# First layer of a hybrid decoder step: projection units reordered, recurrent gate and decay rows moved beside them, head norms in three column parts

**Profile.** How to read it: one execution, slowest core, us unless ns; L and a number is a source line. 1 busy time by engine, 2 the same in 40 slices (tenths; PEclk the granted TensorE clock), 3 DMA queues, 4 the chain that set the end, 5 groups by cost and what they waited for, 6 DMA issues and landing times.

```text
span 3304.2 us, 43492 instructions
## 1 busy us (share of the span) xinstructions
PE 2951.3 (89%) x17384; PEld 2735.9 (83%) x17393; DVE 1370.7 (41%) x1840; ACT 739.0 (22%) x1142; POOL 922.7 (28%) x561
## 2 busy tenths in 40 slices
...
DMA packets 237219, 152.86 MB, mean 46 GB/s; under 512 B 21244, under 2 KB 232885, under 8 KB 236170
## 3 DMA queue, kind: packets, MB, share of 16 engines
...
...
## 4 chain that ended last, share of the span: by engine, by line
PE 70%; DVE 10%; ACT 6%; issue 1%; DMA 0%; ACTq 0%; DVEq 0%
PE ps L1431 52%; ACT junk L896 3%; PE ps L787 2%; PE ps L718 2%; PE ps L751 2%; PE ps L1571 1%; PE ps L1556 1%; PE ps L1480 1%; PE ps L1575 1%; DVE hl L2403 1%; PE ps L820 1%; PE ps L1471 1%; DVE mx L1167 1%; DVE cnt L1122 1%; PE ps L745 1%
## 5 line engine op out<-in xcount | busy, mean ns | idle before, releaser
L1326 POOL TENSOR_TENSOR w_hi<-w_raw,ones 128x512 fp32r<-128x512 f32 (+1 forms) x250 | 370.3, 1481 | 2013.2 <-PE ps L1431 1885.3
L1431 PE MATMUL ps<-xh,w_hi 128*128 128x352 f32 x2928 | 639.7, 327 | 62.7 <-DVE xl L2354 20.7
L1431 PE MATMUL ps<-xh,w_lo 128*128 128x352 f32 x2928 | 635.1, 324 | 0.0
L1431 PE MATMUL ps<-xl,w_hi 128*128 128x352 f32 x2928 | 635.1, 325 | 0.0
L1431 PEld LDWEIGHTS ps<-xh,w_hi 128*128 128x128 f32 x2928 | 503.3, 191 | 67.7 <-issue 62.0
L1431 PEld LDWEIGHTS ps<-xh,w_lo 128*128 128x128 f32 x2928 | 506.7, 189 | 0.0
L1431 PEld LDWEIGHTS ps<-xl,w_hi 128*128 128x128 f32 x2928 | 501.6, 189 | 0.0
L1329 POOL TENSOR_TENSOR w_lo<-w_raw,w_hi 128x512 fp32r<-128x512 f32 (+1 forms) x250 | 481.6, 1927 | 19.6
L2419 DVE TENSOR_TENSOR x<-x,ps 128x1056 f32<-128x1056 f32 x128 | 160.6, 1254 | 502.0 <-PE ps L1431 502.0
L1995 ACT ACTIVATE hs<-hu 128x1056 f32<-128x1056 f32 x64 | 69.6, 1088 | 1253.5 <-DVE hu L2395 1253.5
L1431 PE MATMUL ps<-hh,w_hi 128*128 128x352 f32 x1536 | 333.2, 325 | 13.7 <-DVE hl L2403 13.7
(11 more groups left out here) (374 smaller groups left out, 3010.9 us busy)
## 6 DMA issues: line engine op xcount, KB each, us to landing
...
w_raw<-in_w_down SPq DMA_DIRECT2D x128, 256.0 KB, 2.8
...
x_spill<-x ACTq DMA_DIRECT2D x2, 4224.0 KB, 12.6
...
```

What stands on the lines that cost most here:

```text
L1326: pool.tensor_tensor(w_hi[:, j % 2, 0:n], w_raw[:, j % 2, 0:n], ones[:, 0:1].to_broadcast([P, n]), ALU.mult).then_inc(w_hi_done, 1)
L1431: mm = pe.matmul(ps[:, 3 * (j % 2) + t, 0:n], w[:, j % 2, k * P:(k + 1) * P], r[:, k, c0:c0 + n], start=(k == 0 and p == 0), stop=(k == kt ...
```

**Starting point.**

| what | us |
|---|---|
| median of 3 runs | 3305.92 |
| the profiled execution's own time | 3305.79 |
| its span in the trace | 3304.2 |
| first layer up to the end of the projection (PE) | 0 to 345.3 |
| recurrent stage, decay rows | 345.3 to 424.7 |
| first head norms | 424.7 to 478.9 |
| chunks of the delta rule and sample states | 478.9 to 740.0 |
| second head norms up to the output projection's input | 740.0 to 780.4 |
| rest (output projection, MLP, second layer, MLP) | 780.4 to 3304.2 |

**Task.**

```python
p = xn @ w_in                       # 25 units of 128 columns (the last one narrow: b_raw, a_raw)
u = p[..., :CONV_CH]                # 16 units: 4 recurrent (rg), then q, k, v with 4 each
gate = ...; z = ...                 # 4 units each
uc = causal_dwconv(u, w_conv)       # 4 taps
# recurrent gate, channel by channel
xr = uc[..., :D_RNN] + b_conv
r, ig = sigmoid(blocks(xr) @ wa + ba), sigmoid(blocks(xr) @ wx + bx)
a = exp(-8 * r * softplus(-lam));  b = xr * ig * sqrt(1 - a*a)
h[t] = a[t] * h[t-1] + b[t];       rg_y = h * gelu(gate)
# decay rows
beta = sigmoid(b_raw);             g = -exp(a_log) * softplus(a_raw + dt_bias)
# gated delta: l2norm(q), l2norm(k) over the 128 channels of a head, chunks of 128 tokens
o, S_T = gated_delta(q, k, v, g, beta, S0)
o = rmsnorm(o, dn_w) * silu(z);    y = concat([rg_y, o]) @ w_out
```

**Modification.** The units are computed in the order of the table `REC`: unit 4 to 7 is now the gate (columns 16 to 19), units 8 to 15 are the q and k heads, 16 (`J_ROWS`) the narrow rows, 17 to 20 the v heads, 21 (`J_Z`) to 24 z. All loops over units are written out. The work of the recurrent stage is put between: PE issues the products with `wax` in pieces of 352 columns inside units 4, 5, 8 and 10 (`gate_sums`, through banks 6 and 7), ACT and DVE take the channel groups two at a time, with two sets of `r_t`, `i_t`, `a_t` in place of four. Tails are transposed after units 22 and 23. `wax` is loaded at the program's start, ahead of the weights. Some barriers go. The head norms have their root, reciprocal and scaling per column part, broadcasts through five banks; Silu(z) moves into the projection; in batch 1 the four products with z follow all scalings. In the second layer one semaphore (`pages_in`) is merged into another (`acst_in`).

```diff
...
-        r_t = at("r_t", [P, RT, TOK], F32, G0)
-        i_t = at("i_t", [P, RT, TOK], F32, G0 + 4 * ROW)
-        a_t = at("a_t", [P, RT, TOK], F32, G0 + 8 * ROW)
+        r_t, i_t, a_t = ([at(f"{n}{b}", [P, TOK], F32, M0 + (row + k) * ROW) for b, row in enumerate((12, 8))]
+                         for k, n in enumerate(("r_t", "i_t", "a_t")))
+        REC = [0, 1, 2, 3, 16, 17, 18, 19, 4, 5, 6, 7, 8, 9, 10, 11, 24, 12, 13, 14, 15, 20, 21, 22, 23]
+        J_ROWS, J_Z = 16, 21
...
+            for j in range(U_REC_IN):
+                if j == J_ROWS:
+                    extra[j % 2] += 1
+                split(KT, extra[j % 2])(j, 0)
+                if j == J_ROWS + 2:
+                    pool.wait_ge(S["rg_gated"], RT)
+                    own.did(pool.memset(rows[:, :], 0.0))
+            own.wait()
...
+            def gate_sums(m):
+                def between(k):
+                    if k % 2 == 0 or k > 5:
+                        return
+                    pe.wait_ge(S["xr_r"], m + 1)
+                    pe.wait_ge(S["gate_w"], 64)
+                    for p in (k - 1, k):
+                        g, (c0, w) = p // 3, CUTS352[p % 3]
+                        n = 6 * m + p
+                        if n >= 2:
+                            pe.wait_ge(S["ri_read"], n - 1)
+                        pe.matmul(ps[:, 6 + n % 2, 0:w], wax[:, g, m, :], xr[:, m, c0:c0 + w], start=True, stop=True)\
+                            .then_inc(S["ri_mm"], 1)
+                return between
+
...
+            for j in range(1, U_REC_IN):
+                if j == 4:
+                    unit(KT, xh, xl, CUTS352, None, gate_sums(0))(j, 0)
+                elif j == 5:
+                    unit(KT, xh, xl, CUTS352, None, gate_sums(1))(j, 0)
+                elif j == 8:
+                    pe.wait_ge(S["rg_done"], 1)
+                    unit(KT, xh, xl, CUTS352, None, gate_sums(2))(j, 0)
+                elif j == 10:
+                    pe.wait_ge(S["rg_done"], 2)
+                    unit(KT, xh, xl, CUTS352, None, gate_sums(3))(j, 0)
+                else:
+                    unit(KT, xh, xl, CUTS352)(j, 0)
+                if j == J_Z + 1:
+                    pe.wait_ge(S["uc0"], CT + 1)
+                    pe.wait_ge(S["ri_read"], 6 * RT)
+                    conv_tails(0)
+                    conv_tails(1)
+                if j == J_Z + 2:
+                    conv_tails(2)
+                    conv_tails(3)
+            pe.wait_ge(S["tail_sb"], 3)
...
             def head_norms(batch, n0, rows_of):
 
-                for n, r in enumerate(rows_of):
-                    pe.wait_ge(S["cn_sq"], n0 + n + 1)
-                    for t, (c0, w) in enumerate(CUTS352):
+                for t, (c0, w) in enumerate(CUTS352):
+                    for n, r in enumerate(rows_of):
+                        if t == 0:
+                            pe.wait_ge(S["cn_sq"], n0 + n + 1)
                         mm = pe.matmul(ps[0:NR, t, 0:w], cst[:, C_STRIP, 64 - r:64 - r + NR], sq8[:, n, c0:c0 + w],
                                        start=n == 0, stop=n == len(rows_of) - 1)
-                mm.then_inc(S["cn_mm"], 1)
-                pe.wait_ge(S["cn_rec"], batch + 1)
-                for n, r in enumerate(rows_of):
-                    if n >= 2:
-                        pe.wait_ge(S["cn_out"], n0 + n - 1)
-                    sel = C_SELB + r if r < DN_H else C_SELG + r - 32
-                    for t, (c0, w) in enumerate(CUTS352):
-                        mm = pe.matmul(ps[:, 3 * (n % 2) + t, 0:w], cst[0:NR, sel, :], norm_rows[:, c0:c0 + w],
-                                       start=True, stop=True)
-                    mm.then_inc(S["cn_bc"], 1)
+                    mm.then_inc(S["cn_mm"], 1)
+                for t, (c0, w) in enumerate(CUTS352):
+                    pe.wait_ge(S["cn_rec"], 3 * batch + t + 1)
+                    for n, r in enumerate(rows_of):
+                        q = 3 * n0 + t * len(rows_of) + n
+                        if q >= 5:
+                            pe.wait_ge(S["cn_out"], q - 4)
+                        sel = C_SELB + r if r < DN_H else C_SELG + r - 32
+                        pe.matmul(ps[:, 3 + q % 5, 0:w], cst[0:NR, sel, :], norm_rows[:, c0:c0 + w], start=True, stop=True)\
+                            .then_inc(S["cn_bc"], 1)
 
             pe.wait_ge(S["gate_w"], 96)
             head_norms(0, 0, (0, 1, 2, 3, 32, 33, 34, 35))
...
+            for j in range(RT):
+                rg_unit(j)
+            sigmoids(0)
+            sigmoids(1)
+            decays(0)
+            decays(1)
+            root(0)
+            root(1)
+            gelu(0)
+            gelu(1)
+            gelu(2)
+            gelu(3)
+            sigmoids(2)
+            conv_unit(8, 4)
+            qkv_out(4)
+            conv_unit(9, 5)
+            decays(2)
+            qkv_out(5)
+            sigmoids(3)
+            conv_unit(10, 6)
+            decays(3)
+            qkv_out(6)
+            conv_unit(11, 7)
+            root(2)
+            qkv_out(7)
+            conv_unit(12, 8)
+            root(3)
+            qkv_out(8)
+            for u in range(9, 12):
+                conv_unit(u + 4, u)
...
+            act.dma_start(cst[:, :, :], A["dn_cst"]).then_inc(S["gate_w"], 16)
+            conv_unit(17, 12)
+            qkv_out(12)
 
...
+            conv_unit(18, 13)
+            qkv_out(13)
+            act.wait_ge(S["rows_b"], 1)
+            act.activation(rows[0:DN_H, :], rows_raw[0:DN_H, :], ACT.Sigmoid).then_inc(S["rows_exp"], 1)
+            conv_unit(19, 14)
+            qkv_out(14)
+            own.did(act.activation(rows[64:64 + DN_H, :], rows[64:64 + DN_H, :], ACT.Exp))
+            conv_unit(20, 15)
+            qkv_out(15)
+            for m in range(DN_H):
+                act.wait_ge(set_free, J_Z + m + 3)
+                act.activation(qkvz[:, 12 + m, :], qkvz[:, 12 + m, :], ACT.Silu).then_inc(S["silu_z"], 1)
+                if m == 2:
+                    for k in range(2):
+                        act.wait_ge(S["tail_mm"], k + 1)
+                        act.activation(tail_rows[:, k * 512:(k + 1) * 512], ps[0:3 + DEC_BATCH * 3, 6 + k % 2, :], ACT.Copy)\
+                            .then_inc(S["tail_sb"], 1)
+            for k in range(2, 4):
+                act.wait_ge(S["tail_mm"], k + 1)
+                act.activation(tail_rows[:, k * 512:(k + 1) * 512], ps[0:3 + DEC_BATCH * 3, 6 + k % 2, :], ACT.Copy)\
+                    .then_inc(S["tail_sb"], 1)
...
+            for j in range(RT):
+                conv_evict(j, j)
+                conv_sum(j)
+            plain_unit(4, gate[:, 0, :])
+            plain_unit(5, gate[:, 1, :])
+            rg_inputs(0)
+            plain_unit(6, gate[:, 2, :])
+            rg_inputs(1)
+            rg_scan(0)
+            plain_unit(7, gate[:, 3, :])
+            rg_scan(1)
+            conv_evict(8, 4)
+            rg_gate(0)
+            conv_sum(4)
+            conv_evict(9, 5)
+            rg_gate(1)
+            conv_sum(5)
+            rg_inputs(2)
+            conv_evict(10, 6)
+            conv_sum(6)
+            rg_inputs(3)
+            conv_evict(11, 7)
+            conv_sum(7)
+            rg_scan(2)
+            conv_evict(12, 8)
+            conv_sum(8)
+            rg_scan(3)
+            conv_evict(13, 9)
+            rg_gate(2)
+            conv_sum(9)
+            conv_evict(14, 10)
+            rg_gate(3)
...
+            def head_norms(batch, n0, tiles, factors):
+                for t, (c0, w) in enumerate(CUTS352):
+                    dve.wait_ge(S["cn_sqrt"], 3 * batch + t + 1)
+                    dve.reciprocal(norm_rows[:, c0:c0 + w], norm_rows[:, c0:c0 + w]).then_inc(S["cn_rec"], 1)
+                for t, (c0, w) in enumerate(CUTS352):
+                    for n, tile in enumerate(tiles):
+                        q = 3 * n0 + t * len(tiles) + n
+                        dve.wait_ge(S["cn_bc"], q + 1)
+                        dst = tile[:, c0:c0 + w]
+                        dve.scalar_tensor_tensor(dst, dst, factors[n], ps[:, 3 + q % 5, 0:w], ALU.mult, ALU.mult)\
+                            .then_inc(S["cn_out"], 1)
+
...
-            for n in range(8, 12):
-                dve.wait_ge(S["silu_z"], n - 7)
-                head_scale(n, n % 2, qkvz[:, n - 8, :], prm[:, R_DN:R_DN + 1])
-                dve.wait_ge(S["cn_out"], n + 1)
-                own.did(dve.tensor_tensor(qkvz[:, n + 4, :], qkvz[:, n - 8, :], qkvz[:, n + 4, :], ALU.mult))
+            head_norms(1, 8, [qkvz[:, n, :] for n in range(DN_H)], [prm[:, R_DN:R_DN + 1]] * DN_H)
+            dve.wait_ge(S["cn_out"], 36)
+            for n in range(DN_H):
+                dve.wait_ge(S["silu_z"], n + 1)
+                own.did(dve.tensor_tensor(qkvz[:, 12 + n, :], qkvz[:, n, :], qkvz[:, 12 + n, :], ALU.mult))
...
```

(3 more changed lines are left out.)

349 lines of the change are left out of this document (159 added, 190 removed).

**After the run.** Run time went down by 1.5%.

| | before | after |
|---|---|---|
| median, us | 3306.24 (4 runs, 3305.18 to 3308.79) | 3255.15 (4 runs, 3252.45 to 3256.82) |
| ratio | | 0.9845, 95% interval 0.9833 to 0.9858 |
| the profiled execution (its span) | 3305.79 (3304.2) | 3254.98 (3253.2) |

A forecast was written before the change was run, and what follows sets the result against it. PE bounds the projection, a serial ACT-to-DVE chain the stage before the norms, PE with ACT and DVE ahead the norms. Gains 31.4 + 10.0 + 12.1 = 53.5 from 3305.8 give 3252.3 us; range 3233 to 3274.

The forecast's parts named there:

- A, products and tails among the units: In the first projection's PE queue: 24 products with `wax` add 14.0 us, 16 tail transposes 2.1.
- A, wait in unit 4: PE waits 12 us for ACT's first sigmoid, which stands behind `xr` of all four units; bounds 10 and 15.
- A, wait in unit 10: PE's second pair of products waits 5 us for a sigmoid of group 3 on ACT; bounds 0 and 8.
- wait ahead of unit 24: Tail transposes 2 and 3 wait 3 us for ACT's tail copies, which stand behind the third Silu(z).
- its slack over units 8 to 15: In the projection, DVE's convolution and recurrent work in these units needs 85 of 105 us, so costs nothing.
- A, clock: PE's half clock after waits costs 2 us in unit 4, 2 in units 10 and 24 together; bounds 0 and 7.
- B: First head norms take 44.1 us instead of 54.1, gain 10.0; broadcasts 26.7 after 1.8 saved at full clock.
- Rival B: Head norms' broadcasts all run at full clock, 14.0 us for 26.7 and 7.0 for 12.6; 3234 us, chance 12%.
- C: Second head norms gain 12.1 us: Silu(z) 5.3, root and reciprocal 8.0, clock 1.8, less 3.0 for products with z.
- C (no waits): Rival: in the projection PE doesn't wait in units 4 and 10, 12 + 5 + 4 us less; 3231, chance 8%.
- D (DVE late in units 8 to 15): Rival: in the projection POOL slows DVE's two-input operations, DVE needs 127 us for 105; 22 more, 3274, chance 14%.
- E (clock low in the units with products): Rival: the clock falls in projection units 4, 5, 8 and 10, which hold `wax` products; 69 us more, 3321, chance 3%.

The follow-up runs named there:

- xr3_later: The changed kernel, with ACT taking the sigmoids of channel group 0 before it writes `xr` of group 3; 3245.8 us.
- tails_before_silu: The changed kernel, with ACT making the first two tail copies before the third Silu(z) instead of behind it; 3253.8 us.
- sigmoid3_early: The changed kernel, with ACT taking two sigmoids of group 3 before group 2's exponentials and the other four before unit 9's Silu; 3248.7 us.
- pages_apart: The changed kernel, with the page table's transfer in the second layer on a semaphore of its own again; 3245.1 us.
- norms_alone: The kernel before, with only the change's three `head_norms` functions put in; 3282.3 us, ratio 0.993.

**Why the prediction was right.**

The mechanism held in the three stages that the prediction works out, with one wait missed, and 51 us came where 53.5 were forecast. By its steps:

*A, products and tails among the units.* 24 x 0.585 and 2.1 us: a pair of products took 1.18 us in the stream (122.29, 129.29 and so on in the chain), 14.2 in all. Right. The 16 transposes took 1.6.

*A, wait in unit 4.* Due at 108.5, started at 116.2: 7.7, not 12, under the lower bound of 10; other kernels with the same order up to there gave 7.6 three times, 8.1, and 10.3, which lies inside the bounds. The step that failed is "its taps at 116.4": they ended at 112.8. It took unit 3's taps at their price behind POOL's split (5.73), where, with PE in the lengthened unit 4, no split falls (4.10 in every kernel with whole splits), and it took unit 2's from one trace, though they can be 5.6 or 7.8. That the wait is for `xr` of group 3 and the table load is shown by xr3_later; that its size follows unit 2's taps, by the pairs of numbers under tails_before_silu and xr3_later.

*A, wait in unit 10, wait ahead of unit 24.* 5.7 for 5, 3.1 for 3. Right; sigmoid3_early and tails_before_silu took them away.

*A, missed:* 3.1 us ahead of unit 8. `rg_done` is waited for before the unit, and the scan of group 0 ended at 167.7. POOL's lock made up more than the wait: 1.45 us by the copy of 8 columns, and 2.8 by the inputs of group 1, which stand ahead of the scan in DVE's queue (1.94 and 3.34 us, alone 1.25 and 1.26):

```profile
154.42 1.94 DVE L2180 TENSOR_TENSOR i_t<-xr,i_t 128x1056 f32<-128x1056 f32 x1
156.40 3.34 DVE L2182 TENSOR_TENSOR xr<-a_t 128x1056 f32<-128x1056 f32 x1
```

The prediction covered DVE by its slack over units 8 to 15 (85 of 105 us). That leaves out units 4 to 7, where this scan stands, and slack over a stretch doesn't help a wait at one place in it.

*A, clock.* Behind the waits of 7.57, 2.91 and 5.53 us 1.8, 1.6 and 1.6 were lost, 5.0 for 4. The clock was low for some 3.5 us after 7.57 of idleness (0.50, then 0.58, then 1.00 above). The price "0.7 lost a pass" is too high: it holds the 1.22 of a row, which runs to the modelled end of the last matmul, against 0.49 from start to start. From start to start the first passes of unit 8 lost 0.6, 0.4, 0.4 and 0.2.

Sum: 1.1 (later start of unit 4: 101.8 against 100.7, since unit 1 began at half clock) + 14.2 + 1.6 + 7.7 + 3.1 + 5.7 + 3.1 + 5.0 = 41.5, where the last unit ended 41.7 later than before, and 8.1 behind the last unit (7.8 predicted). Too high in one wait by 4, too low by a missed one by 3: the sum is better than its terms, and that is luck.

*B.* Sums 16.9 (16.8). Broadcasts 24.8, not 26.7: the clock stayed full for the first ten instructions and some 2 us beyond, and fell then (0.53 on average from 415.5 on). 3.7 us were saved, where 1.8 were taken and 3 held to be the most; that term was mis-sized. Rival B (all at full clock, 3234) fell, as the earlier trace rows said. Its rule, of the Trainium skill ("TensorE: Matmul & The Clock Gate", "Part 1: The HAM clock gate"), doesn't fit the broadcasts over 36 rows, busy for 21.23 of 21.5 us at 0.53, and does fit those over 128 rows.

*C.* 14.0 for 12.1, by the same term: 10.6 us of broadcasts instead of 12.6.

*Rest, predicted nothing.* 4.5 us lost. 1.3 at `w_tok` by the merged semaphore: the prediction says that the change touches nothing behind 780.4 us, and this semaphore lies there (shown by pages_apart). 2.1 in the stretch behind it, most of it at a clock of 0.93 instead of 1.00; as 65.4 to 70.6 us come up in the other kernels too, that may be chance. 1.7 at the very end (0.6 came back elsewhere), where the last transfer lands in 6.2 us instead of 4.3:

```profile
out_y_sample<-xtok SPq DMA_DIRECT2D x1, 128.0 KB, 6.2
```

```profile
out_y_sample<-xtok SPq DMA_DIRECT2D x1, 128.0 KB, 4.3
```

It is 4.0 in norms_alone and 5.0 to 6.2 in the kernels made from the changed one. Its cause stays open.

*Rivals.* C (no waits), D (DVE late in units 8 to 15) and E (clock low in the units with products) did not come. D's price per operation was real (3.34 for 1.26), but no read-out was late for it.

*Range.* By its own bounds the least is 3238 (2 + 5 + 4 + 3 under 3252), not 3242. It changes nothing here.
